# Root-mean-square norms of the second block's queries and keys: sums as rows of one bank, spread to the partitions by transfers

### What does this kernel compute?

```python
EPS = RMS_EPS = 1e-6            # ATTN_WIDTH_2 = 512: 8 heads of 64
def rms_norm(x, g):
    xf = x.astype(jnp.float32)
    y = xf * lax.rsqrt(jnp.mean(xf * xf, axis=-1, keepdims=True) + RMS_EPS)
    return (y * g.astype(jnp.float32)).astype(x.dtype)

xin = h @ w_in                  # h: 512 tokens x 1024
qa, ka, va, qm, km, vm, og, ig, fg = jnp.split(xin, cuts, axis=-1)
qa = rms_norm(qa.reshape(B, S, N_ATTN_HEADS, ATTN_HEAD_DIM), q_norm_g) * ATTN_SCALE
ka = rms_norm(ka.reshape(B, S, N_ATTN_HEADS, ATTN_HEAD_DIM), k_norm_g)
attn = dilated_attention(qa, ka, va)
```

### What does the change do?

The sums take the squares as the moving operand and a 32-column slice of the block-diagonal matrix `half` as the stationary one (16 columns of each head, `QN_SAME`). Four tiles fill the 128 rows of one bank: rows 32i to 32i+15 hold tile i's first head, the next 16 rows its second head, each sum 16 times. Mean, root and inverse are computed once for four tiles, 128 x 512 wide, in the index heads' buffers (`qn_rows`). SyncE's queue then copies the 16 equal rows eight times per tile to the 128 partitions: 32 transfers of 16 x 2 KB for the queries, issued behind the load of weight block 6, and 32 for the keys behind that of block 7. TensorE's turns are gone. The norms read the spread tile from `g[:, 4:8]`.

```diff
--- before.py
+++ after.py
@@ -38,6 +38,7 @@
 LAYER_BLOCKS = B_MLP + 8 * CHUNKS
 
 C_QA, C_KA, C_VA, C_IF, C_QM, C_KM, C_VM, C_OG, C_OUT, C_FF = 0, 2, 4, 6, 7, 9, 11, 13, 15, 19
+QN_ROWS, QN_SAME, QN_BLOCKS = 32, 16, (6, 7)
 HEAD2_SLOTS = [t for t in range(2 * C_IF, 2 * C_OUT) if t != 2 * C_IF + 1]
 F_ROW, LOW_ROW = 32, 64
 IF_ROWS = LOW_ROW + F_ROW + MH
@@ -325,7 +326,7 @@
         qn_ms = sem("qn_ms")
         qn_root = sem("qn_root")
         qn_spread = sem("qn_spread")
-        qn_turned = sem("qn_turned")
+        qn_inverse = sem("qn_inverse")
         qk_normed = sem("qk_normed")
         v2_ready = sem("v2_ready")
         mc_first = sem("mc_first")
@@ -442,6 +443,8 @@
 
             return w[:, slot, :].rearrange("p (k c) -> p k c", k=KT)[:, HK * kh:HK * (kh + 1), u * P:(u + 1) * P]
 
+        qn_rows = (iq[:, 0, :], iq[:, 1, :], ik[:, 0, :])
+
         def in_bank(b):
             return ps[b][:, :].rearrange("p (k c) -> p k c", k=HK)
 
@@ -498,6 +501,17 @@
                         in_tile, in_group = other_half(r, e, half_)
                         sync.dma_start(in_group, in_tile).then_inc(gathered, 16)
 
+            def spread_inverses(e):
+
+                sync.wait_ge(qn_inverse, e + 1)
+                if e:
+                    sync.wait_ge(qk_normed, AT)
+                for i in range(AT):
+                    for to in range(0, P, QN_SAME):
+                        row = QN_ROWS * i + QN_SAME * (to // HD)
+                        sync.dma_start(g[to:to + QN_SAME, AT + i, :], qn_rows[2][row:row + QN_SAME, :]
+                                       ).then_inc(qn_spread, 16)
+
             for n in range(2, BLOCKS):
                 sync.wait_ge(w_lo_ready, 4 * (n - 1))
                 if n - 2 in FAST_BLOCKS:
@@ -507,6 +521,8 @@
                 if 0 <= l < LAYERS:
                     for r in [r for r, slot in enumerate(ROPE_SLOT) if slot // 2 == j]:
                         gather(l, r)
+                if n - LAYERS * LAYER_BLOCKS in QN_BLOCKS:
+                    spread_inverses(QN_BLOCKS.index(n - LAYERS * LAYER_BLOCKS))
             for n in range(KT):
                 sync.wait_ge(x_final, n + 1)
                 sync.dma_start(out[n * P:(n + 1) * P, :], x[:, n, :]).then_inc(stored, 16)
@@ -977,26 +993,15 @@
                             last.then_inc(tile_done, 1)
                 shift_rows(s, 1)
 
-            def qk_sums(r):
-
-                pe.wait_ge(qn_sq, r + 1)
-                if r == AT:
+            def qk_sums(e):
+
+                pe.wait_ge(qn_sq, AT * (e + 1))
+                if e:
                     pe.wait_ge(qn_ms, 1)
-                c = 8 * (r % AT)
-                for tt in range(TT):
-                    last = nc.tensor.matmul(ps[6][:, c + 2 * tt:c + 2 * tt + 2], g[:, r % 2, tt * P:(tt + 1) * P],
-                                            half[:, 0:P:HD], start=True, stop=True)
+                for i in range(AT):
+                    last = nc.tensor.matmul(ps[6][QN_ROWS * i:QN_ROWS * (i + 1), :], half[:, HD - QN_SAME:HD + QN_SAME],
+                                            g[:, i, :], start=True, stop=True)
                 last.then_inc(qn_ss, 1)
-
-            def qk_turn(r):
-
-                pe.wait_ge(qn_spread, r + 1)
-                if r >= 2:
-                    pe.wait_ge(qk_normed, r - 1)
-                for tt in range(TT):
-                    last = nc.tensor.transpose(ps[4 + r % 2][:, tt * P:(tt + 1) * P],
-                                               g[:, 2 + r % AT, tt * P:(tt + 1) * P], ident)
-                last.then_inc(qn_turned, 1)
 
             def a_turns():
 
@@ -1050,12 +1055,8 @@
                             gate_rows(t, s)
                     elif j > 1:
                         tile(L, t + u, s, KT, u * P, a_hi, a_lo, low)
-                    for r in {3: (0, 1), 4: (2, 3)}.get(t + u, (t + u - 1,) if 5 <= t + u <= 8 else ()):
-                        qk_sums(r)
-                    for first in (AT + 1, 2 * AT + 1):
-                        if t + u - first in (0, 1):
-                            for e in range(2):
-                                qk_turn(first - AT - 1 + 2 * (t + u - first) + e)
+                    if t + u in (AT, 2 * AT):
+                        qk_sums((t + u) // AT - 1)
                     pair, part = divmod(HEAD2_SLOTS.index(t + u), 4) if t + u in HEAD2_SLOTS else (-1, 0)
                     if part == 0 and 1 <= pair <= AT:
                         if pair == 1:
@@ -1570,15 +1571,16 @@
                             nc.scalar.activation(q[:, i, :], g[:, 6 + i, :], ACT.Identity, bias=shift_sum[:, i:i + 1])
                         act.drain()
                     if 0 < j < C_VA:
-                        act.wait_ge(qn_ss, t - 1)
+                        if t >= AT:
+                            act.wait_ge(qn_ss, 1)
                         dst = q[:, t, :] if t < AT else k[:, t - AT, :]
                         if t >= 2:
                             nc.scalar.activation(dst, ps[b][:, :], ACT.Copy)
-                            nc.scalar.activation(g[:, t % 2, :], ps[b][:, :], ACT.Square).then_inc(qn_sq, 1)
+                            nc.scalar.activation(g[:, t % AT, :], ps[b][:, :], ACT.Square).then_inc(qn_sq, 1)
                             act.drain().then_inc(bank_free[b], 1)
                     if t in (AT, 2 * AT):
                         act.wait_ge(qn_ms, t // AT)
-                        nc.scalar.activation(qcol[:, 1, :], qcol[:, 0, :], ACT.Sqrt).then_inc(qn_root, 1)
+                        nc.scalar.activation(qn_rows[1], qn_rows[0], ACT.Sqrt).then_inc(qn_root, 1)
                     if j in (C_VA + 1, C_VM + 1):
                         first = C_VA if j < C_IF else C_VM
                         for tt in (2 * u, 2 * u + 1):
@@ -2281,23 +2283,23 @@
                 nc.vector.scalar_tensor_tensor(x[:, n, :], x[:, n, :], sp[:, SP_GFIN + n:SP_GFIN + n + 1], ps[4][:, :],
                                                ALU.mult, ALU.mult)
 
-            def qk_columns(e):
-
-                dve.wait_ge(qn_ss, AT * (e + 1))
-                nc.vector.tensor_scalar(qcol[:, 0, :], ps[6][:, 0:32], 1.0 / HD, EPS, ALU.mult, ALU.add).then_inc(qn_ms, 1)
+            def qk_inverse(e):
+
+                mean, root_, inverse = qn_rows
+                dve.wait_ge(qn_ss, e + 1)
+                nc.vector.tensor_scalar(mean, ps[6][:, :], 1.0 / HD, EPS, ALU.mult, ALU.add).then_inc(qn_ms, 1)
                 dve.wait_ge(qn_root, e + 1)
-                refine(qcol[:, 2, :], qcol[:, 1, :], qcol[:, 0, :], qcol[:, 1, :])
-                dve.drain()
-                for r in range(AT):
-                    nc.vector.tensor_copy(g[:, 2 + r, :].rearrange("p (t c) -> p t c", t=2 * TT),
-                                          qcol[:, 2, 8 * r:8 * r + 8].unsqueeze(2).to_broadcast([P, 2 * TT, HD])
-                                          ).then_inc(qn_spread, 1)
-
-            def qk_norm(r):
-                dst, gain = (q[:, r, :], SP_QG) if r < AT else (k[:, r - AT, :], SP_KG)
-                dve.wait_ge(qn_turned, r + 1)
-                nc.vector.scalar_tensor_tensor(dst, dst, sp[:, gain:gain + 1], ps[4 + r % 2][:, :], ALU.mult, ALU.mult
-                                               ).then_inc(qk_normed, 1)
+                if e:
+                    dve.wait_ge(qn_spread, 16 * AT * (P // QN_SAME))
+                refine(inverse, root_, mean, root_, qn_inverse)
+
+            def qk_norms(e):
+
+                dve.wait_ge(qn_spread, 16 * AT * (P // QN_SAME) * (e + 1))
+                for i in range(AT):
+                    dst, gain = ((q, SP_QG), (k, SP_KG))[e]
+                    nc.vector.scalar_tensor_tensor(dst[:, i, :], dst[:, i, :], sp[:, gain:gain + 1], g[:, AT + i, :],
+                                                   ALU.mult, ALU.mult).then_inc(qk_normed, 1)
 
             def m_gaps(h):
 
@@ -2312,12 +2314,9 @@
                     t = 2 * j + u
                     b = t % 4
                     if t in (AT, 2 * AT):
-                        qk_columns(t // AT - 1)
-                    for first in (AT + 1, 2 * AT + 1):
-                        if t - first in (0, 1):
-                            for e in range(2):
-                                qk_norm(first - AT - 1 + 2 * (t - first) + e)
-                            dve.drain()
+                        qk_inverse(t // AT - 1)
+                        qk_norms(t // AT - 1)
+                        dve.drain()
                     if j == C_IF:
                         dve.wait_ge(tile_done, nth(L, LAYER_TILES, t))
                         row, col, at = (row_b, SP_BF, F_ROW) if u else (row_a, SP_BI, 0)
```

### What does the profiler show before the change?

The page is one execution under the profiler, slowest core; times in us unless marked ns, Lnnn a source line. Parts: engine busy times, 40 slices in busy tenths (PEclk is TensorE's granted clock), DMA queues, the critical chain, the costliest instruction groups (busy, mean ns, idle before and its releaser), DMA issues.

```text
span 2029.7 us, 29825 instructions
## 1 busy us (share of the span) xinstructions
PE 2024.5 (100%) x10888; PEld 1711.7 (84%) x10888; DVE 1222.9 (60%) x2144; ACT 894.0 (44%) x1361; POOL 1033.8 (51%) x770
## 2 busy tenths in 40 slices
PE   9999999999999999999999999999999999999999
PEld 7788778889899877877788899898877788989898
DVE  5677336576757637854366767567445478647363
ACT  5124353536445422144445355364446544536352
POOL 5454335476564754543354765557333334656554
PEclk9999999999999999999999999999999999999999
DMA  6322212343543343221223344422221213233223
GB/s 223 107 102 85 83 63 97 122 161 110 187 145 125 105 130 102 98 89 63 83 97 136 135 156 152 167 104 99 88 100 64 82 42 104 84 104 105 104 105 104
DMA packets 37492, 223.99 MB, mean 110 GB/s; under 512 B 6012, under 2 KB 6524, under 8 KB 11744
## 3 DMA queue, kind: packets, MB, share of 16 engines
q1 hardware_dynamic: 31424, 193.48, 27.6%
q10 hardware_dynamic: 5920, 28.55, 4.1%
HBM read 215.59 MB, written 2.10 MB: 107 GB/s over the span
## 4 chain that ended last, share of the span: by engine, by line
PE 98%; DVE 1%; DMA 0%; DVEq 0%; ACT 0%; issue 0%; SPq 0%; ACTq 0%
PE ps L607 18%; PE ps L609 18%; PE ps L608 18%; PE ps L764 6%; PE ps L766 6%; PE ps L765 6%; PE ps L624 3%; PE ps L625 3%; PE ps L626 3%; PE ps L692 2%; PE ps L656 1%; PE ps L657 1%; PE ps L658 1%; PE ps L713 1%; PE ps L702 1%; PE ps L734 0%
## 5 line engine op out<-in xcount | busy, mean ns | idle before, releaser
L520 POOL TENSOR_TENSOR w_lo<-w_raw,w_hi 128x512 fp32r<-128x512 f32 x540 | 726.3, 1376 | 770.6 <-ACT w_hi L1197 760.4
L1197 ACT ACTIVATE w_hi<-w_raw 128x2048 fp32r<-128x2048 f32 x134 | 256.1, 1911 | 382.8 <-PE ps L609 289.0
L607 PE MATMUL ps<-a_hi,w_hi 128*128 128x512 f32 (+1 forms) x880 | 349.2, 397 | 0.0
L609 PE MATMUL ps<-a_hi,w_lo 128*128 128x512 f32 (+1 forms) x880 | 343.2, 390 | 0.0
L608 PE MATMUL ps<-a_lo,w_hi 128*128 128x512 f32 (+1 forms) x880 | 342.8, 390 | 0.0
L539 POOL TENSOR_TENSOR w_lo<-w_raw,w_hi 128x512 fp32r<-128x512 f32 x164 | 214.3, 1329 | 161.1 <-ACT w_hi L1324 161.1
L609 PE MATMUL ps<-b_hi,w_lo 128*128 128x512 f32 x612 | 238.1, 389 | 0.0
L608 PE MATMUL ps<-b_lo,w_hi 128*128 128x512 f32 x612 | 238.1, 389 | 0.0
L607 PE MATMUL ps<-b_hi,w_hi 128*128 128x512 f32 x612 | 238.1, 389 | 0.0
L607 PEld LDWEIGHTS ps<-a_hi,w_hi 128*128 128x128 f32 (+1 forms) x880 | 164.4, 187 | 47.1 <-issue 9.7
L609 PEld LDWEIGHTS ps<-a_hi,w_lo 128*128 128x128 f32 (+1 forms) x880 | 164.4, 187 | 36.3
(11 more groups left out here) (406 smaller groups left out, 4534.3 us busy)
## 6 DMA issues: line engine op xcount, KB each, us to landing
w_raw<-in_weights SPq DMA_DIRECT2D x176, 1024.0 KB, 4.9
v<-in_ada ACTq DMA_DIRECT2D x24, 1024.0 KB, 5.0
out<-x SPq DMA_DIRECT2D x8, 256.0 KB, 2.0
x<-in_x_in SPq DMA_DIRECT2D x3, 512.0 KB, 7.3
w_raw<-in_weights SPq DMA_DIRECT2D x4, 256.0 KB, 5.8
yc<-in_c_rows ACTq DMA_DIRECT2D x2, 512.0 KB, 3.2
bias<-in_mult_bias ACTq DMA_DIRECT2D x1, 640.0 KB
x<-in_x_in SPq DMA_DIRECT2D x2, 256.0 KB, 4.6
```

Source lines behind the costliest of these rows:

```text
L520: nc.gpsimd.tensor_tensor(w_lo[:, s, piece], w_raw[:, s, piece], f32(w_hi[:, s, piece]), ALU.subtract).then_inc(w_lo_ready, 1)
L607: nc.tensor.matmul(o, wh, hi(kt), start=kt == 0, stop=False)
L609: last = nc.tensor.matmul(o, wl, hi(kt), start=False, stop=kt == depth - 1)
L1197: nc.scalar.activation(w_hi[:, n % 2, :], w_raw[:, n % 2, :], ACT.Copy).then_inc(w_hi_ready, 1)
```

### How fast was the old version?

| what | value |
|---|---|
| time, median of 3 | 2031.3 us (2031.28 to 2031.53) |
| profiled execution, its own time | 2031.48 us |
| profiled execution, span | 2029.7 us |
| TensorE matmuls busy | 2024.5 us, 100% of the span |
| VectorE, ScalarE, GpSimd busy | 1222.9, 894.0, 1033.8 us |
| chain that ended last, TensorE's share | 98% |
| granted TensorE clock over the span | 1.0 |

### Faster or slower?

The kernel now needs 1.2% more time.

The kernel became slower: 2055.93 us (2055.41 to 2056.58, 4 runs) against 2031.41 us (2031.28 to 2031.86), a ratio of 1.012 with a 95% interval of 1.0107 to 1.0132, or 24.5 us. The profiled execution has a span of 2054.4 us, 24.7 us above the 2029.7 us of before.

What follows compares the result with a forecast made beforehand. TensorE was taken to bound the stretch: it gains about 8 us but stands about 22 us before the first scores, so the end moves by 16 us plus perhaps 1 us for the clock; predicted 2048 us, range 2039 to 2056.

Steps and rivals of the forecast that it cites:

- this start, near 1453: SyncE's queue: the first batch of 32 copies follows the weight load, now near 1453 us, and lands near 1474.
- The gain on TensorE: TensorE at sums and turns: about 10 us of work replaced by eight full-width products, gaining about 8 us.
- four products with different output rows run together: TensorE, new sums: a group of four costs two 0.64 us records, about 1.1 us; one by one the gain is 3 us.
- The chain through the queue: SyncE and VectorE before the first scores: batches, inverse and norms end near 1507.5; TensorE stands about 22 us, end moves 16.
- 0.57 us for each copy: SyncE's queue: 0.54 us issue of an existing same-size copy, about 0.57 with its gap, so 18 us per batch of 32.
- The key inverse: VectorE after the query norms: wide reciprocal 3.35 us, whole chain about 7.5 us, ending near 1484.
- The lower clock: TensorE on resuming after its wait: a slower granted clock, perhaps 1 us more, which no row prices.
- The way to the other side: SyncE's queue: 32 transfers at a quarter of that cost, chain ends before TensorE arrives, 8 us gain stays: 2023 us; faster 0.06.

### Why was the prediction right?

**The main cause.** The kernel lost 24.5 us because TensorE's first attention scores came 21.7 us later, at the end of a chain that is mostly the issue of small copies. The 64 spread copies are issued one by one on SyncE's queue, 0.63 us from one to the next, 20.9 and 20.3 us for the two batches of 32. The second batch cannot start before the first has landed, the query norms have freed the buffers and the key inverse is made. The key norms end at 1513.3 us, and TensorE stands for 25.8 us before the first scores. With every second copy left out the kernel took 2032.1 us against 2055.9; with all copies but half their bytes, 2054.6; with none, 2023.2, against 2031.4 before the change. The first batch also began 5.3 us after its data were ready, behind a weight load that waited for GpSimd in the same queue; the forecast had this start, near 1453.

**The gain on TensorE, forecast as 8 us, was right.** The sums and turns that held TensorE about 10 us became two groups of four side-by-side products of 1 us each. Without transfers the first scores come 8.4 us earlier and the kernel is 8.1 us faster than before the change. The forecast that four products with different output rows run together held: eight records in 0.99 us.

**The chain through the queue, forecast to turn this into a loss of about 16 us, was right in its links and short in its sizes.** It put the first scores at 1507.5 us and they came at 1513.4. The forecast took 0.57 us for each copy from the earlier layers' gathers, 18 us for a batch; the copies came 0.63 us apart, with records of 0.59 us where those gathers had 0.54, and one of 1.37 us in the first batch: 2.7 and 2.1 us more for the two batches. The first batch began at 1454.2 and not at 1453, 1.2 us more. The key inverse was put at about 7.5 us and took 9.4 (1479.4 to 1488.8), 1.9 us more. Together about 8 us on the chain, of which 2 are given back, mostly because a batch's last copy landed 1.4 us behind the end of the last issue and not 2 to 3. The trace of the kernel before had a nearer row for the spacing. Behind each such gather stand two copies of half the size, 8 rows of 2 KB, in one row of the timeline here, and they took longer to issue, not shorter:

```profile
63.64 1.30 SPq L499 DMA_DIRECT2D g<-k  x2
```

Their records are 0.63 to 0.64 us (medians) where those of 16 rows have 0.54. That the price of an issue does not go by the bytes could be read there.

**The lower clock, forecast as perhaps 1 us, was mis-sized.** After the pause TensorE worked for about 6 us at a granted 0.5 (1.2 GHz): from the first to the second scores it took 9.6 us and not 6.7, so 2.9 us. 21.7 us from the later scores and 2.9 from the clock make 24.6 of the 24.7 us of the span. The 2.9 us is itself not fixed: in the kernels with half the bytes, with the keys' inverse first and with half of the copies, the same stretch took 8.3, 8.4 and 8.5 us, so 1.5 to 1.8 more than before the change.

These two sizes, about 6 and 2 us, are why the measured 2055.9 lies at the upper end of the range of 2039 to 2056 and not at 2048. It is inside by 0.1 us, and two of the four executions were above 2056: the links of the chain were foreseen, but that the sum of their errors still fitted into the range was luck.

**A wait the forecast did not name.** TensorE also waited 3.4 us before the gate tile, because ScalarE's queue held the keys' root, itself waiting for VectorE, ahead of the rounding of that tile's weights. By the order of the waits it did not add to the end: without it TensorE would have come to the scores 3.4 us earlier and stood there 3.4 us longer. No run takes it away alone.

**The way to the other side, cheap issues and 2023 us, did not occur,** but the time it named, 2023 us, is what the kernel takes with no transfers at all: 2023.2 us. Even with half of the copies, 2032.1 us, nothing of the gain is left; TensorE still stood for 6.4 us and then worked at the lower clock.

**Where the bytes stand.** Halving them changed the batches by 0.3 us and 0. The order of the vector work counts by its own length: with the keys' inverse made ahead of the query norms, the second batch and the scores came 9.3 us earlier, 2045.9 us. What was not run is the same number of copies issued from two queues, and the first batch placed ahead of the weight load.

### What carries over to other kernels?

A spread by many small copies is priced by the number of issues on one queue, not by bytes: multiply the count by the spacing of copies that stand in a row in a profile, not by the record of a single one (here 0.63 us against 0.57, a tenth more), and follow the result through every wait on it up to the bounding engine. Work taken off the bounding engine is worth its time only if the work put in its place ends before that engine arrives; here 10 us of sums and turns left it and 41 us of issues came onto the path of its next input. A pause of the bounding engine costs more than its length when the granted clock falls in it; here that was 1.5 to 2.9 us more.

### What did the runs show of the hardware that was not expected?

- The same two VectorE operations of 128 x 512 took 1.36 and 1.60 us at 1485.77 and 1487.20 us in the changed kernel, while GpSimd split a weight block, and 0.43 and 0.69 us with the keys' inverse moved ahead, while GpSimd was idle. GpSimd's four pieces took 5.72 us in the first case. The rows of GpSimd, of the changed kernel and of the one with the keys first:

```profile
1485.43 5.72 POOL L536 TENSOR_TENSOR w_lo<-w_raw,w_hi 128x512 fp32r<-128x512 f32 x4 [1.91 <-ACT w_hi L1198]
```

```profile
1459.30 5.03 POOL L536 TENSOR_TENSOR w_lo<-w_raw,w_hi 128x512 fp32r<-128x512 f32 x4 [5.56 <-ACT w_hi L1198]
1471.48 0.80 POOL L552 TENSOR_TENSOR w_hi<-w_raw,w_hi 128x288 fp32r<-128x288 f32 x1 [7.16 <-ACT w_hi L1198]
```

  This makes the inverse 1.8 us longer in the changed kernel. In the kernel with half of the bytes the same two operations, again beside GpSimd, took 1.36 and 1.60 us, and in the one with half of the copies, with GpSimd idle, 0.43 and 0.69. That the two engines hinder each other is read from these rows alone; no run isolates it.
- What a pause cost in clock did not follow its length. The first scores took 2.08 us in place of 1.13 in all four kernels that paused. From the first to the second scores it was 9.61 us behind a pause of 25.75, 8.28 behind 25.59, 8.35 behind 20.15 and 8.52 behind 6.36, against 6.74 without a pause. By the granted clock of short stretches, the clock was back about 6 us after the first scores began in the first case and 3.3 to 3.8 us after in the other three. What sets this moment is not shown.
- A copy of 16 rows was issued in 0.54 us (median) in the earlier layers and in 0.59 us in the batches, whether its rows had 2 KB or 1 KB; a copy of 8 rows of 2 KB took 0.63 to 0.64 us (medians) in the earlier layers. What makes these differences, and the single copy of 1.1 to 1.6 us in the first batch of three of the kernels, stays open.
